# An encoder layer on eight cores: TensorE's four column groups take four blocks of output columns instead of four parts of the contraction

**Profiler page.** How to read it: one execution, slowest core, us unless ns; L and a number is a source line. 1 busy time by engine, 2 the same in 40 slices (tenths; PEclk the granted TensorE clock), 3 DMA queues, 4 the chain that set the end, 5 groups by cost and what they waited for, 6 DMA issues and landing times.

```text
span 799.2 us, 7118 instructions; the slowest of 8 cores (781.0 to 799.2 us)
## 1 busy us (share of the span) xinstructions
PE 616.0 (77%) x3068; PEld 265.2 (33%) x3068; DVE 117.4 (15%) x257; ACT 89.6 (11%) x146; POOL 4.3 (1%) x13
## 2 busy tenths in 40 slices
PE   4999999999788998966857666666666676656775
PEld 3758453784424557321321111011110111101122
DVE  4163423103201121100020000000000000000011
ACT  2022652103104031000010000000000000000001
POOL 0010000000000000000000000000000000000000
PEclk9888888888785589875565555555555555556559
DMA  8997999958999999999999999999999999999992
GB/s 263 343 327 264 326 335 340 340 219 269 321 343 342 339 336 337 341 344 340 329 342 341 347 341 334 337 346 339 326 346 344 334 345 340 339 339 340 339 342 112
DMA packets 36174, 259.09 MB, mean 324 GB/s; under 512 B 4072, under 2 KB 4080, under 8 KB 5040
## 3 DMA queue, kind: packets, MB, share of 16 engines
q1 hardware_dynamic: 35712, 256.27, 94.5%
q0 software_dynamic: 432, 2.37, 1.0%
HBM read 258.36 MB, written 0.27 MB: 324 GB/s over the span
## 4 chain that ended last, share of the span: by engine, by line
DMA 58%; PE 38%; DVE 2%; SPq 1%; ACT 1%; issue 1%; DVEq 0%
DMA ring<-in_w_up 29%; DMA ring<-in_w_down 13%; PE ps L434 8%; DMA ring<-in_xo 8%; PE ps L451 5%; PE ps L470 4%; PE ps L571 4%; DMA gate_w<-in_w_up 4%; DMA ring<-in_xq 3%; PE ps L515 2%; PE ps L612 2%; PE ps L614 2%; PE ps L633 2%; DMA ring<-in_w_in 1%; PE ps L732 1%; PE ps L747 1%
## 5 line engine op out<-in xcount | busy, mean ns | idle before, releaser
L434 PE MATMUL ps<-ring,h 128*32 128x512 f32 x576 | 125.0, 972 | 78.0 <-DMA ring<-in_w_up 69.7
L747 PE MATMUL ps<-ring,gla_area 128*32 128x512 f32 x472 | 99.1, 948 | 47.2 <-DMA ring<-in_w_down 38.6
L451 PEld LDWEIGHTS ps<-late,stage 128*128 128x128 f32 x448 | 81.1, 272 | 66.9 <-issue 62.9
L451 PE MATMUL ps<-late,stage 128*128 128x32 f32 x448 | 87.2, 351 | 1.8 <-DVE stage L965 1.3
L434 PE MATMUL ps<-ring,gla_area 128*32 128x512 f32 x352 | 65.5, 853 | 18.7 <-DMA ring<-in_xo 11.9
L434 PEld LDWEIGHTS ps<-ring,h 128*32 128x32 f32 x576 | 15.8, 136 | 180.0 <-DMA ring<-in_w_up 120.2
L790 ACT COPY stage<-ps 128x512 f32<-128x512 f32 x29 | 17.0, 586 | 505.0 <-PE ps L434 492.1
L965 DVE COPY stage<-ps 128x512 f32<-128x512 f32 x28 | 19.4, 692 | 222.2 <-PE ps L434 207.8
L747 PEld LDWEIGHTS ps<-ring,gla_area 128*32 128x32 f32 x472 | 12.9, 136 | 110.1 <-DMA ring<-in_w_down 89.3
L470 PE MATMUL ps<-h_all,ring 128*128 128x256 f32 x128 | 34.0, 433 | 11.1 <-DMA ring<-in_w_in 11.1
L470 PEld LDWEIGHTS ps<-h_all,ring 128*128 128x128 f32 x128 | 28.0, 220 | 16.4 <-issue 11.6
(11 more groups left out here) (220 smaller groups left out, 353.5 us busy)
## 6 DMA issues: line engine op xcount, KB each, us to landing
ring<-in_w_up SPq DMA_DIRECT2D x59, 1024.0 KB, 33.4
ring<-in_w_down SPq DMA_DIRECT2D x59, 1024.0 KB, 34.2
ring<-in_w_in SPq DMA_DIRECT2D x32, 1024.0 KB, 22.0
ring<-in_xv SPq DMA_DIRECT2D x15, 1024.0 KB, 32.4
ring<-in_xo SPq DMA_DIRECT2D x15, 1024.0 KB, 32.6
ring<-in_xk SPq DMA_DIRECT2D x14, 1024.0 KB, 33.1
ring<-in_xq SPq DMA_DIRECT2D x13, 1024.0 KB, 21.5
ring<-in_w_out SPq DMA_DIRECT2D x11, 1024.0 KB, 13.6
```

Source lines behind the costliest of these rows:

```text
L434: mm = pe.matmul(ps[c * TOK:(c + 1) * TOK, g % 2, :], chunk(GROUPS * i + c), slot(s)[:, c, :], start=(i == 0), stop=(i == len(g_slots[g]) ...
L451: mm = pe.matmul(fold_ps[g % 2][:, i, :], stage[:, g % 2, i * P:(i + 1) * P], fold_m, start=True, stop=True)
L747: mm = pe.matmul(ps[c * TOK:(c + 1) * TOK, 4 + n, :], hid[:, j % 2, c, :], slot(s)[:, c, :], start=(j == 0), stop=(j == FF_BLKS - 1), tile ...
```

**Starting point.**

| | before |
|---|---|
| time, median of 3 runs | 796.65 us (796.59 to 805.74) |
| profiled execution: its time, its span on the slowest core | 801.0 us, 799.2 us |
| TensorE matmuls, busy | 616.0 us (77%), 3068 instructions |
| weight loads, VectorE, ScalarE, busy | 265.2, 117.4, 89.6 us |
| DMA, bytes and mean rate | 259.09 MB, 324 GB/s |
| chain that ended last | DMA 58%, TensorE 38%, VectorE 2% |
| fold products (L451) on TensorE | 448, 87.2 us |

**Task.**

```python
for l in range(DEPTH):
    h = rmsnorm(x, norm_mix_pre[l])
    aq, ak, av, bq, bk, bv, bg, zf, zb, cx, cy = jnp.split(h @ w_in[l], offsets, axis=-1)
    oa = windowed_gqa(aq, ak, av, rel_bias, attn_sink[l])
    ob = gla_mixer(bq, bk, bv, bg, zf, zb, ...)
    oc = rglru_mixer(cx, cy, ...)
    mixed = jnp.concatenate([oa, ob, oc], axis=-1) @ w_out[l]
    x = x + rmsnorm(mixed, norm_mix_post[l])
    h = rmsnorm(x, norm_x_pre[l])
    memn = rmsnorm(mem, norm_mem[l])
    x = x + rmsnorm(cross_attention(h, memn, xq[l], xk[l], xv[l], xo[l]), norm_x_post[l])
    h = rmsnorm(x, norm_ff_pre[l])
    ff = jnp.square(jax.nn.relu(h @ w_up[l])) @ w_down[l]
    x = x + rmsnorm(ff, norm_ff_post[l])
```

**Change tried.** The four column groups of an own-token product now take the same 128 rows of the contraction and four different blocks of 512 output columns. A weight slot is therefore 128 rows of all 2048 columns. After 16 slots the whole result stands in one bank, with the 32 tokens of each column block in one band of partitions: no partial sums are left, and no fold. Where the next product contracts over it, it is copied to SBUF once (the row) and transposed by four transposes. At the end of a sublayer it isn't transposed: square sum, gain and residual are taken in this layout, the sum over the four bands by one product with a 0/1 matrix (same_tok), and only the new x is transposed for the next sublayer. The a-queries, b-gate and conv gate become one such product over 16 slots (w_own), ahead of the b-values. The b-key slots are released one by one. The w_out slots are loaded and used between the a-key/value slots: four for the recurrence's output after the second, four for the b-heads' after the third, eight after the fourth. The feed-forward goes in 4 groups of 2048 hidden columns in place of 16 of 512. The number of slots, the bytes and the own-token matmuls are as they were.

```diff
-    slots = [("w_in", i) for i in range(4 * len(IN_BLOCKS))]
-    for name in ("w_out", "xq", "xk", "xv", "xo"):
-        slots += [(name, i) for i in range(16)]
-    for j in range(FF_BLKS):
-        slots += [("w_up", 4 * j + i) for i in range(4)]
-        if 0 < j < FF_BLKS - 1:
-            slots += [("w_down", 4 * (j - 1) + i) for i in range(4)]
-    slots += [("w_down", 4 * j + n) for n in range(4) for j in (FF_BLKS - 2, FF_BLKS - 1)]
+    slots = [("w_full", i) for i in (*CX, *BQ)] + [("w_own", kc) for kc in range(KC)]
+    slots += [("w_full", i) for i in (*BV, *AK[0:2])] + [("w_out", kc) for kc in range(12, 16)]
+    slots += [("w_full", AK[2])] + [("w_out", kc) for kc in range(8, 12)] + [("w_full", AK[3])]
+    slots += [("w_out", kc) for kc in range(8)]
+    for name in ("xq", "xk", "xv", "xo"):
+        slots += [(name, i) for i in range(KC)]
+    for g in range(FF_GROUPS):
+        slots += [("w_up", KC * g + kc) for kc in range(KC)]
+        if g > 0:
+            slots += [("w_down", KC * (g - 1) + kc) for kc in range(KC)]
+    slots += [("w_down", KC * (FF_GROUPS - 1) + kc) for kc in range(KC)]
     return slots
...
+            def product(s, bank, chunk, start, stop):
+                arrive(s)
+                for n in range(4):
+                    mm = pe.matmul(ps[n * TOK:(n + 1) * TOK, bank, :], chunk(n), slot(s)[:, n, :], start=start, stop=stop, tile_position=(0, n * TOK))
+                mm.then_inc(slots_used, 1)
...
+            def row_transposed(r):
+                pe.wait_ge(row_staged, r + 1)
                 for i in range(CPB):
-                    mm = pe.matmul(fold_ps[g % 2][:, i, :], stage[:, g % 2, i * P:(i + 1) * P], fold_m, start=True, stop=True)
-                mm.then_inc(folded, 1)
+                    mm = pe.transpose(row_T_ps(r)[:, i].rearrange("p n t -> p (n t)"), stage[:, r % 2, i * P:(i + 1) * P], ident)
+                mm.then_inc(row_T, 1)
...
+            for i, s in enumerate(BQ):
+                arrive(s)
+                for c in range(GROUPS):
+                    mm = pe.matmul(ps[c * TOK:(c + 1) * TOK, 0, :], own_h(GROUPS * i + c), slot(s)[:, c, :],
+                                   start=(i == 0), stop=(i == GROUPS - 1), tile_position=(0, c * TOK))
+                if i == GROUPS - 1:
+                    mm.then_inc(bqk_mm, 1)
+                if i == 0:
+                    pe.wait_ge(z_ready, 1)
+                    pe.wait_ge(rs_tok_ready, 1)
+                for kc in range(GROUPS * i, GROUPS * (i + 1)):
+                    for tok in range(TT):
+                        mm = pe.matmul(bk_ps[tok], h_all[:, kc, tok * P:(tok + 1) * P], weights(BQ[0], kc)[:, BQK:2 * BQK],
+                                       start=(kc == 0), stop=(kc == KC - 1))
+                mm.then_inc(slots_used, 1)
+                if i == 0:
+                    for tok in range(TT):
+                        mm = pe.matmul(la_ps[:, tok, :], z_T[:, tok * P:(tok + 1) * P], gate_low, start=True, stop=True)
+                    mm.then_inc(la_mm, 1)
...
+            def own_columns(kc):
+                product(SLOT["w_own", kc], ROW_BANK[OWN_ROW], lambda n: own_h(kc), kc == 0, kc == KC - 1)
+            for kc in range(8):
+                own_columns(kc)
...
+                product(SLOT["w_out", kc], Y_BANK[0], lambda n: mix[:, kc, :], kc == 12, kc == 7)
+            keys_and_values(0)
...
+            keys_and_values(1)
             pe.wait_ge(o_squared, 1)
             pe.matmul(o_ssq_ps, ones[:, :], o_sq.rearrange("p a n -> p (a n)"), start=True, stop=True).then_inc(o_ssq, 1)
+            for kc in range(12, 16):
+                mixed(kc, oc_ready)
+            keys_and_values(2)
+            for kc in range(8, 12):
+                mixed(kc, ob_ready)
+            keys_and_values(3)
...
+            def sublayer_out(k):
+                pe.wait_ge(y_squared, k + 1)
+                pe.matmul(Y_SUM, same_tok[:, :], y_ss, start=True, stop=True).then_inc(y_sum, 1)
+                if k < 2:
+                    pe.wait_ge(x_added, k + 1)
+                    for i in range(CPB):
+                        mm = pe.transpose(NEXT_T[:, i].rearrange("p n t -> p (n t)"), x_tok[:, i * P:(i + 1) * P], ident)
+                    mm.then_inc(new_T, 1)
+                    pe.wait_ge(n_squared, k + 1)
+                    pe.matmul(N_SUM, same_tok[:, :], n_ss, start=True, stop=True).then_inc(n_sum, 1)
+                    pe.wait_ge(h_ready, k + 1)
...
+            def up(g, kc):
+                product(SLOT["w_up", KC * g + kc], ROW_BANK[UP_ROW + g], lambda n: h[:, kc, :], kc == 0, kc == KC - 1)
+            def down(g, kc):
+                pe.wait_ge(hid_ready, g + 1)
+                product(SLOT["w_down", KC * g + kc], Y_BANK[2], lambda n: hid[:, g % 2, kc, :], g == 0 and kc == 0, g == FF_GROUPS - 1 and kc == KC - 1)
+            for kc in range(KC):
+                up(0, kc)
+            gain_rows(2)
+            for g in range(1, FF_GROUPS):
+                for kc in range(KC):
+                    up(g, kc)
+                    if g == 1 and kc == 1:
+                        row_transposed(UP_ROW)
+                for kc in range(KC):
+                    down(g - 1, kc)
+                    if kc == 1:
+                        row_transposed(UP_ROW + g)
+            for kc in range(KC):
+                down(FF_GROUPS - 1, kc)
+            sublayer_out(2)
...
+                act.wait_ge(slots_used, Y_USED[k])
+                nc.scalar.activation(junk, ps[:, Y_BANK[k], :], ACT.Square, accum_out=y_ss).then_inc(y_squared, 1)
+                act.wait_ge(y_sum, k + 1)
+                nc.scalar.activation(y_rs, Y_SUM, ACT.Sqrt, scale=1.0 / D, bias=eps[:, :]).then_inc(y_sd, 1)
+                if k < 2:
+                    act.wait_ge(x_added, k + 1)
+                    nc.scalar.activation(junk, x_tok, ACT.Square, accum_out=n_ss).then_inc(n_squared, 1)
+                    act.wait_ge(n_sum, k + 1)
+                    nc.scalar.activation(n_rs, N_SUM, ACT.Sqrt, scale=1.0 / D, bias=eps[:, :]).then_inc(n_sd, 1)
...
+                dve.wait_ge(y_squared, k + 1)
+                dve.wait_ge(gain_ready, k + 1)
+                nc.vector.tensor_tensor(y_gained, ps[:, Y_BANK[k], :], post_gain[:, :], ALU.mult)
                 dve.wait_ge(y_sd, k + 1)
-                own(nc.vector.reciprocal(stat[:, 0:TOK], stat[:, 0:TOK]))
-                own(nc.vector.tensor_tensor(gained[:, :, :], gained[:, :, :], over_chunks(stat[:, 0:TOK]), ALU.mult))
-                nc.vector.tensor_tensor(x[:, :, :], x[:, :, :], gained[:, :, :], ALU.add).then_inc(x_added if k < 2 else out_ready, 1)
+                own(nc.vector.reciprocal(y_rs, y_rs))
+                nc.vector.scalar_tensor_tensor(out=x_tok, in0=y_gained, scalar=y_rs, in1=x_tok, op0=ALU.mult, op1=ALU.add) \
+                    .then_inc(x_added if k < 2 else out_ready, 1)
                 if k < 2:
-                    dve.wait_ge(x_added, k + 1)
-                    own(nc.vector.tensor_tensor(h[:, :, :], x[:, :, :], gain(NEXT_GAIN[k]), ALU.mult))
-                    dve.wait_ge(n_ssq, k + 1)
-                    nc.vector.reduce_sum(stat[:, TOK:2 * TOK], N_STAT.rearrange("p (c n) -> p n c", n=TOK), AX_X).then_inc(n_ms, 1)
+                    dve.wait_ge(new_T, k + 1)
+                    nc.vector.tensor_tensor(by_block(h), NEXT_T, gain(NEXT_GAIN[k]), ALU.mult).then_inc(h_ready, 1)
                     dve.wait_ge(n_sd, k + 1)
-                    own(nc.vector.reciprocal(stat[:, TOK:2 * TOK], stat[:, TOK:2 * TOK]))
-                    nc.vector.tensor_tensor(h[:, :, :], h[:, :, :], over_chunks(stat[:, TOK:2 * TOK]), ALU.mult).then_inc(n_ready, 1)
+                    nc.vector.reciprocal(n_rs, n_rs).then_inc(rs_next, 1)
```

More of the change, by code:

```diff
@@ L50 @@
 XPB = X_DIM // P
-FF_BLKS = D_FF // NB
+FF_GROUPS = D_FF // D
 REL = SEQ + TOK - 1
@@ L245, in build_program @@
         own_x = gained
+        x_tok, y_gained, junk = (v.rearrange("p k n -> p (k n)") for v in (x, gained, squares.rearrange("p (k n) -> p k n", k=KC)))
         x_part = stage.rearrange("p a n -> p (a n)").rearrange("p (i n) -> p i n", i=4)
@@ L333, in build_program @@
[L333 to L349, removed]
+        OWN_ROW, XQ_ROW, TMP_ROW, XV_ROW, UP_ROW = 0, 1, 2, 6, 7
+        ROW_USED = [used("w_own", KC - 1), used("xq", KC - 1)] + [used("xk", 4 * n + 3) for n in range(4)] + [used("xv", KC - 1)]
@@ L350, in build_program, with row_T_ps @@
+        ROW_USED += [used("w_up", KC * g + KC - 1) for g in range(FF_GROUPS)]
+        ROW_BANK = [1, 1, 0, 1, 0, 1, 0, 0, 1, 0, 1]
+        T_BANK = [0, 2, 2, 3, 2, 3, 2, 2, 3, 2, 3]
+        Y_BANK, Y_USED = (7, 1, 4), (used("w_out", 7), used("xo", KC - 1), len(SLOTS))
+        Y_SUM, N_SUM, NEXT_T = ps[:, 3, 0:1], ps[:, 2, 0:1], banks(0, CPB, 4, TOK)
+        GAIN_BANK = (1, 5, 5)
         POST_GAIN = ("norm_mix_post", "norm_x_post", "norm_ff_post")
         NEXT_GAIN = ("norm_x_pre", "norm_ff_pre")
+        def row_T_ps(r):
```

(144 more changed lines are left out.)

360 lines of the change are left out of this document (125 added, 235 removed).

**Forecast.** The prediction took the DMA, full at 342 GB/s from 240 us on, as the bound, leaving only earlier DMA idle time and the end to gain: 796.65 - 6.4 - 2.7 - 0.5 = 787 us, range 779 to 793.

**Effect.** The kernel now needs 1.2% less time.

| | before | after |
|---|---|---|
| time on the first chip, median (lowest to highest) | 797.25 us (796.59 to 805.74) | 788.85 us (788.05 to 791.69) |
| ratio, 95% interval | | 0.9881 [0.9846, 0.9916] |
| profiled execution: time, span of the slowest core | 801.0, 799.2 us | 788.05, 785.9 us |
| TensorE matmuls, weight loads, busy | 616.0, 265.2 us | 553.1, 186.7 us |
| DMA, mean rate | 324 GB/s | 330 GB/s |

The kernel became 1.2% faster, 8.4 us, where 787 us had been forecast. On a third chip, in a later run of both kernels as they are, the ratio was 1.0011 [0.9895, 1.0127], no difference shown. The comparisons leave out executions in which one die is more than 1% longer at a lower clock, and on that chip this leaves of the kernel before only executions in which no core's span passed 789 us, and of the changed one also three in which a pair of cores fell to a low clock.

A forecast was written before the change was run, and what follows sets the result against it.

The forecast's parts named there:

- last 0.5 us: Last amount subtracted in the prediction's sum, 0.5 us, given without a named place or reason.
- From 240 us on the DMA is the bound, so the folds there are worth almost nothing.: From 240 us on: DMA full at 342 GB/s, 3.07 us per slot, so almost nothing of 87 us of folds counts.
- The end gives 2.7 us.: After the last landing's product: 8.7 us shrink to about 6, as stage copy, fold and one sum fall away.
- Of 12 us idle behind the keys 6 stay and 6.4 are gained.: DMA idle time from 160 us, some 12 us: w_out slots return buffers faster; text gains 6, sum subtracts 6.4.
- The idle time from 60 to 100 us stays.: DMA idle time between 60 and 100 us, about 5.6, stays: the slots used by 83 us are the same eight.

**Why the sum of the prediction came out, and where its terms were off.**

The prediction said 787 us and faster; measured were 788.85 us against 797.25. The change works in two places, and runs on a second chip tell them apart. The larger part, and by these experiments the main cause, is the new layout with its folds gone: alone it took 5.4 us off (792.70 against 798.07). Without folds TensorE no longer falls behind at the end: in five traces with the new layout a core's chain of waits went on for 6.1 to 7.3 us after its last transfer, in four with the old one for 8.8 to 35.3 us, on the mean of eight cores 17 to 20. The second part is the DMA's idle time while TensorE's key/value products hold the buffers, on cores at a low clock: with the w_out slots put between the key slots as well, the kernel took 8.0 us less than before (790.07). What the early release of the b-query/key slots adds to these two, 0.2%, lies within the intervals. The sum came out near in part by luck: it had the second part too large and the first too small. Its last 0.5 us has no row behind it, and it subtracts 6.4 us where its text had found 6; no run shows either.

- **From 240 us on the DMA is the bound, so the folds there are worth almost nothing.** The rate fits: on every core 337 to 340 GB/s from 220 to 760 us before and 339 to 340 after.
- **The end gives 2.7 us.** This term, with the folds at nothing, was mis-sized. It was read from one core that still waited for its last transfer. On the slowest core of each kernel the end shrank by 1.6 us only (8.7 to 7.1), as the last product ran at the low level there, 1.97 us for 1.10; on other cores of both kernels it took either time. But the part of a core's span that is not DMA idle time before 220 us fell from 775.5 to 771.2 us (means of eight cores, first chip), from 775.7 to 770.5 on a third chip, and from 773.0 to 768.0 between the kernel before with the early release and the new layout alone, run together on the second chip: 4.3 to 5.2 us.
- **Of 12 us idle behind the keys 6 stay and 6.4 are gained.** The mechanism was right: with half of the key/value products left out of the kernel before, pairs of cores at a low clock ended at 789 to 791 us on the third chip where they had ended at 799 to 806, and the DMA lost 3 us there (12 in the kernel before, on the first chip). The size was right only for the two traces of the first chip (four slowest cores, 100 to 220 us: 12.3 to 5.3 us lost), and these differ in clock too, 0.83 and 0.90 from 20 to 60 us. The changed kernel's cores that stood at 0.81 from 20 us on, on the third chip, lost 8.2 us, 4.1 less than before. On the second chip 15.8 us were lost with the slots in a row and 11.4 between them, at nearly the same clock, and 17.3 and 14.8 on one and the same slow core; the time fell by 2.6. A dip that the prediction did not count opened in the attention, 243 GB/s from 190 to 200 us. The Trainium skill, Perfetto Trace Analysis, Optimization Strategy, says that a repeating gap on the engine that should be saturated can mean that there isn't enough memory for the next tile to be allocated. The traces agree: 158 to 218 GB/s from 160 to 180 us on the four slowest cores of the kernel before and the two of the new layout alone, where SyncE waited up to 12.4 us for a key or value product to free a buffer.
- **The idle time from 60 to 100 us stays.** On the first chip the loss from 20 to 100 us fell from 6.0 to 2.9 us. But those cores had clocks of 0.90 in place of 0.83 from 20 us on, when both kernels still do the same work. At 0.81 the changed kernel lost 6.6 and 8.4 us there, and the kernel before with half of its key/value products, which releases the b-query/key slots late, 6.2 and 7.1. So the reading held at equal clock, and a part of the difference between the two profiled executions is the clock and not the change. Putting the late release back into the changed kernel cost 0.2%, within the intervals.
- **What the prediction left out** is that the cores differ. Before, the fastest core, at a high clock, ended at 781 us with 1.3 us lost behind the keys, and had next to none of that time to win. On a third chip the comparison gave 1.0011 [0.9895, 1.0127]: pairs of cores at a high clock ended at 776 to 780 us where they had at 780 to 789, pairs at a low one at 788 to 792 where they had at 799 to 806, but the medians mixed them in other shares: 5 of 6 executions of the changed kernel had a low pair, 13 of 30 of the kernel before.

Two things stay open. The kernel before with the early release alone took 6.5 us less on the second chip. Added to the 5.4 and 2.6 us of the other parts that is more than the whole, so the parts don't add up or something else was in it: its clock was 1.00 until 80 us and its DMA full, and without a trace of the kernel before from there the clock's part can't be told from the edit's. And whether the change itself alters how often a pair falls to the low clock isn't settled by counts as small as 5 of 6 and 13 of 30.

**What to carry to other kernels.**

Where a kernel streams weights through a ring, its time is the stream's own plus what the stream stood still, and both can be read per core from windows of the rate; do that for the fastest core too, as it tells how much idle time there is to win at all. Put slots that TensorE uses up quickly (1 us here) between those it holds long (8.4 us), as early as their inputs allow. Price TensorE's work at the end at the clock that it has while it waits for transfers, not at its best: work that hides behind a full DMA elsewhere can be the bound in the last slots.

**What the runs showed of the hardware.**

The kernel before took 797.25 us on the first chip, 798.07 on the second (17 executions) and 791.78 on the third (21 executions, 785.29 to 807.43): the same program, and up to 6.3 us between chips, beside the 8.4 us of the change.
